# Projection units in the order values, keys, queries, Fourier, with the first value slab begun during the modulation

## The chip, the core and the metric

One core of a Trainium2 chip runs the whole program. The time is device microseconds of one execution; of three runs the median counts. TensorE (PE), VectorE (DVE), ScalarE (ACT), GpSimd (POOL) and SyncE (SP, which here only issues loads) each run a program written by hand, joined by semaphores.

## The reference

One layer over 128 context tokens and 512 latent tokens of width 1024. Only its first half matters here:

```python
sh1, sc1, gt1, sh2, sc2, gt2 = modulation(cond, w_mod, b_mod)   # einsum(silu(cond), w_mod) + b_mod
h = rmsnorm(x, g_pre_mix) * (1 + sc1) + sh1
z = jnp.einsum('bsd,de->bse', h, w_in)
q, k, v, f, ga, gf = jnp.split(z, splits, axis=-1)    # 768, 768, 768, 256, 1024, 1024 columns
# latent q and k are rotated (axial_rope); o = diff_attention(q, k, v), with cached context keys
fg = f.reshape(B, S, N_FOURIER_GROUPS, FOURIER_GROUP_DIM)
fm = jnp.fft.fft2(fg, axes=(1, 3), norm='ortho').real   # over tokens and over 64 channels
merged = sigmoid(ga) * (o @ w_pa) + sigmoid(gf) * (fm @ w_pf)
```

Then follow `w_out`, a second modulated norm, and an expert-choice SwiGLU mixture of 16 experts.

## The kernel before, in words

All of SBUF is placed by hand, and the order of work on each engine is the order in which its program is written. The stages on PE: transposes of the normalised rows (`x_lat`, and the context's tile), products of the conditioning vector with the modulation weights (`mod_rows`, 16 matmuls each) and their way back into columns (`mod_T`, 4 matmuls each); the Fourier columns of the projection; 30 units of the projection; the Fourier transform; attention with the gates between its parts; the router; the experts.

**Projection.** `w_in` comes in slabs of up to 384 columns, `INP`. A unit of `UNITS` is one slab and one tile of 128 tokens (four latent tiles, one of context): 8 contraction steps of 128, three matmuls each, since every operand is a rounded high part and a remainder (`in_hi`, `in_lo`, `hT_hi`, `hT_lo`) in the rounded fp32 type. ACT rounds a slab (`in_high`, four pieces) and DVE forms the remainder (`in_low`, four pieces); `SPLIT_AT` sets at which units of the slab before this happens, two pieces each at its third and fourth unit. Results go to four PSUM banks in turn, so that a unit waits for the bank of the unit four before. DVE rotates the latent tiles of q and k out of PSUM (`rotate`); PE transposes each tile behind the next unit (`transposes`). The Fourier columns are the first four units, in plain fp32 with channels on the output's partitions (`f_part`, weights stationary, result `fT`), interleaved with the modulation.

**Row dots.** Half of the modulation vectors come from DVE alone: 24 blocks of 128 rows of `w_mod`, two dot products each (`row_dots`), from half slabs `m_half` of two blocks, two buffers. `ROW_UNITS` gives the unit at which DVE, after what it does for that unit, takes each block. DVE takes its work strictly in this order.

**Loads.** SP issues the loads in the order of `FLOW`, on one queue, and waits before each one until its buffer is free: an `in` slab waits for the last unit of the slab two before, a half slab for the dots of the half two before. What is behind a waiting load waits as well.

**Fourier transform.** Before: a channel transform of each token tile (`chan`, 10 matmuls, copies to `Gs` by DVE), then the transform over tokens, for the context (`dftc`) and the latents (`dftl`). The first gate matmuls (`gate_piece`) follow; they need `gq_hi` from ACT and `gq_lo` from DVE (`gate_low`, four pieces at this place).

## Time and profile before

| | |
|---|---|
| median of three runs | 1912.04 us (1911.52 to 1912.18) |
| span of the profiled execution, first instruction to last | 1910.2 us |
| the profiled execution's own time | not recorded apart; the median is 1.8 us above the span |
| PE busy | 1880.5 us, 98% of the span |
| DVE, ACT, POOL busy | 534.2, 298.4, 141.7 us |
| DMA | 644.66 MB, mean 337 GB/s |
| chain that ended last, by engine | PE 95%, DVE 2%, DMA 2% |

In the page, `L997` is the one helper that issues every matmul, so its groups are told apart by their tiles (`ps<-chan,fT` is the channel transform). In a timeline, a row is a run of like instructions: start, length, engine, line, operation, output and inputs, count, and in brackets the idle time before it with what ended it. Busy times of PE come from modelled ends and overlap a little from row to row, so that the distance between two starts is the better duration.

### The profile page before, as it was taken

To read this page: it belongs to the slowest core of one execution; us is meant where nothing else is said; L and a number is where in the kernel's file an instruction comes from. 1 tells how busy PE (TensorE), PEld (TensorE's weight loads), DVE (VectorE), ACT (ScalarE), POOL (GpSimd) and SP (SyncE) were. 2 spreads that over 40 slices of the span, in tenths; PEclk is the share of its full clock that TensorE was granted. 3 is DMA by queue.
4 is the path that set the end of the run, shared out by engine and by line. 5 is a ranking of instruction groups with operands and counts; after the bars stand their busy time and mean duration, and the time that the engine had idled before them with its cause. 6 is when DMAs were issued, how large, how long until landed. Compare 5 with 4: busy or idle time off the path is not lost.

```text
span 1910.2 us, 36676 instructions
## 1 busy us (share of the span) xinstructions
PE 1880.5 (98%) x16685; PEld 892.3 (47%) x16685; DVE 534.2 (28%) x971; ACT 298.4 (16%) x544; POOL 141.7 (7%) x222
## 2 busy tenths in 40 slices
PE   6999999999999999999999999999999999999998
PEld 3999888889833333333333333333333333333332
DVE  3687466656362010101101110101101110110114
ACT  4322355543310000000000000000000000000001
POOL 2000000000211000101000010101000010100004
PEclk9999999999999999999999999999999999999999
DMA  9744111123489999999999999999999999999996
GB/s 357 301 159 168 56 48 45 64 108 119 167 328 423 419 425 421 416 427 419 426 419 425 419 425 416 417 415 419 418 419 419 412 419 417 418 420 419 420 407 261
DMA packets 63011, 644.66 MB, mean 337 GB/s; under 512 B 7536, under 2 KB 10112, under 8 KB 22416
## 3 DMA queue, kind: packets, MB, share of 16 engines
q1 hardware_dynamic: 55392, 618.38, 77.9%
q0 software_dynamic: 6608, 20.85, 3.4%
q8 instruction: 131, 2.15, 0.5%
...
## 4 chain that ended last, share of the span: by engine, by line
PE 95%; DVE 2%; DMA 2%; issue 0%; POOL 0%; ACT 0%; POOLq 0%; SPq 0%; DVEq 0%; ACTq 0%
PE ps L997 93%; PE ps L1178 1%; DVE m_dump L1990 1%; DMA xn_dram<-xq 1%; DMA xe<-xn_dram,idx_g 0%; DMA m_half<-in_w_mod_rows 0%; DMA x<-in_x_sample 0%; PE ps L1005 0%; PE ps L1100 0%; PE ps L1307 0%; DVE in_lo L1966 0%; DVE Gs L2051 0%; PE ps L1201 0%; PE ps L1034 0%; POOL rsx L844 0%
## 5 line engine op out<-in xcount | busy, mean ns | idle before, releaser
L997 PE MATMUL ps<-ring,xeT 128*32 128x512 f32 (+1 forms) x9216 | 914.2, 557 | 2.1 <-DVE xeT L2330 2.1
L997 PEld LDWEIGHTS ps<-ring,xeT 128*32 128x32 f32 x9216 | 298.8, 110 | 609.7 <-issue 605.3
L997 PE MATMUL ps<-ring,hidT 128*32 128x512 f32 x3840 | 418.0, 592 | 0.0
L2427 DVE TENSOR_TENSOR hid<-sil,ps 128x768 f32<-128x768 f32 (+1 forms) x48 | 42.6, 887 | 897.6 <-ACT sil L1831 897.6
L997 PEld LDWEIGHTS ps<-ring,hidT 128*32 128x32 f32 x3840 | 124.9, 110 | 283.7 <-issue 283.7
L1831 ACT ACTIVATE sil<-ps 128x768 f32<-128x768 f32 (+1 forms) x48 | 36.3, 757 | 955.7 <-PE ps L997 955.1
L997 PE MATMUL ps<-hT_hi,gq_hi 128*128 128x320 f32 x256 | 86.5, 338 | 0.0
L997 PE MATMUL ps<-in_hi,hT_hi 128*128 128x384 f32 x240 | 82.3, 343 | 0.1
L997 PE MATMUL ps<-in_lo,hT_hi 128*128 128x384 f32 x240 | 80.5, 335 | 0.0
L997 PE MATMUL ps<-in_hi,hT_lo 128*128 128x384 f32 x240 | 80.3, 335 | 0.0
L997 PE MATMUL ps<-hT_hi,gq_lo 128*128 128x320 f32 x256 | 79.1, 309 | 0.0
L997 PE MATMUL ps<-hT_lo,gq_hi 128*128 128x320 f32 x256 | 79.0, 309 | 0.0
L925 POOL COPY idx_g<-idxT 128x1 int32 x42 | 13.7, 367 | 855.5 <-DVE xs L2409 855.5
L2440 DVE COPY yb<-ps 16x512 f32<-16x512 f32 x15 | 10.4, 696 | 190.8 <-PE ps L997 190.8
L1838 ACT ACTIVATE yr<-ps,gA 64x512 f32<-64x512 f32 x30 | 20.5, 683 | 262.2 <-PE ps L997 262.0
L1990 DVE CUSTOM_DVE_ANT_0 m_dump<-m_half,sil_row 128x1024 f32<-128x1024 f32 x48 | 58.7, 1223 | 3.1 <-DMA m_half<-in_w_mod_rows 1.6
L2073 DVE TENSOR_REDUCE negm<-ps 128x1 f32<-128x640 f32 (+1 forms) x60 | 40.2, 712 | 37.9 <-PE ps L997 37.6
L1676 ACT ACTIVATE pr<-ps,negm 128x640 f32<-128x640 f32 (+1 forms) x60 | 42.0, 705 | 53.2 <-DVE negm L2073 53.2
L876 POOL DMA_INDIRECT xe<-xn_dram,idx_g x48 | 46.6, 971 | 40.3 <-POOL idx_g L925 11.1
L997 PEld LDWEIGHTS ps<-hT_hi,gq_hi 128*128 128x128 f32 x256 | 48.2, 188 | 2.8
L997 PEld LDWEIGHTS ps<-hT_lo,gq_hi 128*128 128x128 f32 x256 | 48.3, 189 | 0.2
L997 PEld LDWEIGHTS ps<-hT_hi,gq_lo 128*128 128x128 f32 x256 | 48.1, 188 | 0.0
...
## 6 DMA issues: line engine op xcount, KB each, us to landing
ring<-in_w_gu SPq DMA_DIRECT2D x128, 2048.0 KB, 23.3
...
ring<-in_w_gu_rest SPq DMA_DIRECT2D x64, 1536.0 KB, 18.9
last_block<-in_w_dn_last SPq DMA_DIRECT2D x16, 1024.0 KB, 19.3
m_half<-in_w_mod_rows SPq DMA_DIRECT2D x12, 1024.0 KB, 5.6
in_slab<-in_w_in_blocks SPq DMA_DIRECT2D x6, 1536.0 KB, 6.5
...
```

Source lines behind the costliest of these rows:

```text
L876: pool.indirect_dma_start(xe[:, g, :], None, rows, bass.IndirectOffsetOnAxis(ap=idx_g[g][:, :], axis=0)).then_inc(done, 16)
L925: pool.tensor_copy(idx_g[g][:, :], idxT[:, g, bass.ds(e + 2, 1)]).then_inc(idxg_set, 1)
L997: return pe.matmul(out, lhsT, rhs, start=first, stop=last, **kw)
L1178: last = pe.transpose(ps[:, 4, n * P:(n + 1) * P], pr[2 * (i % 2) + 1][:, j * P:(j + 1) * P], ident)
L1676: act.activation(pr[2 * (i % 2) + c][:, 0:w], ps[:, 2 * c:2 * c + 2, :].rearrange("p b n -> p (b n)")[:, 0:w], ACT.Exp, bias=negm[:, n:n + ...
L1831: act.activation(sil[:, :, 0:GW[G]], ps[:, b:b + 3, 0:GW[G]], ACT.Silu).then_inc(sil_ready, 1)
L1838: last = act.activation(yr[0:CL, 512 * n:512 * n + 512], ps[CL * n:CL * n + CL, 3, :], ACT.Copy, scale=gA[CL * n:CL * n + CL, bass.ds(numb ...
L1990: dve.tensor_tensor_reduce(m_dump[:, :], m_half[h % 2][:, b % 2, :], sil_row[:, c, :], 1.0, 0.0, ALU.mult, ALU.add, modT[:, 4 * NMB + b, c ...
L2073: dve.tensor_reduce(negm[:, n:n + 1], ps[:, 2 * c:2 * c + 2, :].rearrange("p b n -> p (b n)")[:, 0:w], AXX, ALU.max, negate=True).then_inc ...
L2427: dve.tensor_tensor(hid[:, :, 0:n], sil[:, :, 0:n], ps[:, b:b + 3, n:2 * n], ALU.mult).then_inc(hid_ready, 1)
L2440: dve.tensor_copy(yb[CL:CT, :], ps[CL + 32:CT + 32, 4, :]).then_inc(yb_high, 1)
```

## The change

The projection's order becomes values, keys, queries, Fourier (slabs 1 to 7; units 0 to 34, five for each slab). The Fourier columns are rounded and split like the others, tokens on the output's partitions (`f_rows`), as the last five units, 256 columns wide. Units 0 to 3 (the first value slab, latents) are computed contraction step by contraction step, `first_slab`, as soon as a step's modulated rows and weights are rounded. DVE now modulates all latent rows and ACT rounds them, one contraction step at a time. The modulation slabs share two buffers, so that the third and fourth wait for the products with the first and second. The transform is over tokens first (`waves`, from `f_rows`), then over channels. Loads of `dftl`, `dftc` and `chan` move behind slab 4, those of cached keys and values to the end of `FLOW`. The diff, cut:

```diff
-
...
+        INP = [0] + 6 * [HALF] + [FW]
+        N_IN = len(INP) - 1
...
+        FLOW = [("mod", N_M1), ("half", 0), ("half", 1), ("mod", N_M1 + 1), ("in", 3), ("half", 2), ("half", 3), ("in", 4),
+                ("half", 4), ("half", 5), ("in", 5), ("half", 6), ("half", 7), ("in", 6), ("half", 8), ("half", 9), ("in", 7),
+                ("half", 10), ("half", 11)]
...
-        UNITS = [("f", 0, c, t) for t in (0, NL) for c in range(2)]
-        for n, kind in enumerate("kkqqvv"):
-            UNITS += [(kind, 1 + n, n % 2, t) for t in range(NT)]
+            return in_slab[(i + 1) % 2] if kind == "in" else slab[ROUND.index(i) % 2]
+
+        UNITS = [(kind, 1 + n, half, t)
+                 for n, (kind, half) in enumerate((("v", 0), ("v", 1), ("k", 0), ("k", 1), ("q", 0), ("q", 1), ("f", 0)))
+                 for t in range(NT)]
...
+        MOD_AT, MOD_T_AT = {4: [4], 7: [5]}, {5: [4], 8: [5]}
+        ROW_UNITS = (4, 4, 5, 5, 6, 7, 8, 9, 10, 12, 14, 15, 17, 19, 20, 22, 24, 25, 27, 29, 30, 31, 32, 33)
         ROWS_AT = {u: [b for b in range(NB) if ROW_UNITS[b] == u] for u in ROW_UNITS}
         SPLIT_AT = {}
-        for n in range(2, 7):
+        for n in range(3, N_IN + 1):
             u0 = min(u for u, x in enumerate(UNITS) if x[1] == n - 1)
             for u, piece in ((u0 + 2, 0), (u0 + 2, 1), (u0 + 3, 2), (u0 + 3, 3)):
                 SPLIT_AT.setdefault(u, []).append((n, piece))
```

The start on PE, and the transform:

```diff
+            def first_slab(k, tiles):
+                pe.wait_ge(hh_ready, k + 1)
+                pe.wait_ge(high_ready, k // 2 + 1)
+                w_hi, w_lo = in_hi[0][:, k, :], in_lo[0][:, k, :]
+                for t in tiles:
+                    mm(ps[:, bank(t), 0:HALF], hT_hi[:, k, t * P:(t + 1) * P], w_hi, k == 0, False)
+                pe.wait_ge(low_ready, k // 2 + 1)
+                for t in tiles:
+                    mm(ps[:, bank(t), 0:HALF], hT_hi[:, k, t * P:(t + 1) * P], w_lo, False, False)
+                pe.wait_ge(hl_ready, k + 1)
+                for t in tiles:
+                    last = mm(ps[:, bank(t), 0:HALF], hT_lo[:, k, t * P:(t + 1) * P], w_hi, False, k == KD - 1)
+                if k == KD - 1:
+                    last.then_inc(z_done, 1)
+
...
+            pe.wait_ge(h_even, 4)
+            pe.wait_ge(h_odd, 4)
+            first_slab(0, range(NL))
+            x_context()
+            first_slab(1, range(NL))
+            mod_rows(2)
+            first_slab(2, range(NL))
             pe.wait_ge(h_odd, 6)
-            for k in range(4):
...
             mod_T(2)
-            for k in range(1, 4):
-                f_part(1, k, 0, LAT)
             mod_rows(3)
...
+            first_slab(3, range(NL))
             mod_T(3)
...
+            for k in (4, 5):
+                first_slab(k, range(NL))
+            for t in range(NL):
+                for k in (6, 7):
+                    first_slab(k, (t,))
```

```diff
+            def waves_of(c):
                 for part in range(2):
                     n0, n1 = ((0, HC), (HC, HC + HS))[part]
                     for t in range(NL):
...
-
-            pe.wait_ge(fm_ev, 2)
+                        last = mm(ps[:, 4 + 2 * c + part, 0:n1 - n0], f_rows[:, t, c * P:(c + 1) * P], dftl[:, t, n0:n1],
+                                  t == 0, t == NL - 1)
+                    last.then_inc(g_done, 1)
...
+            def channels_of(c):
+                for part in range(2):
+                    n0, n1 = ((0, HC), (HC, HC + HS))[part]
+                    pe.wait_ge(g_ev, 2 * c + part + 1)
+                    mm(ps[:, 4 + 2 * c + part, 0:n1 - n0], chan[:, part * P:(part + 1) * P], waves[:, c, n0:n1],
+                       True, True).then_inc(fm_done, 1)
...
+            pe.wait_ge(mod_summed, NMB)
+            pe.wait_ge(t_ev, len(QK))
+            wait_unit(pe, len(UNITS) - 2)
+            waves_of(0)
+            wait_unit(pe, len(UNITS) - 1)
+            for c in range(2):
+                mm(ps[:, 1 + 2 * c, 0:2 * CTX], f_rows[:, NL, c * P:(c + 1) * P],
+                   dftc[:, :, :].rearrange("p x n -> p (x n)"), True, True).then_inc(g_done, 1)
+            waves_of(1)
+            channels_of(0)
+            for c in range(2):
+                pe.wait_ge(ctx_ev, c + 1)
+                for part in range(2):
+                    last = mm(ps[:, 1 + 2 * c, 0:CTX], chan[:, part * P:(part + 1) * P],
+                              waves_c[:, c, part * CTX:(part + 1) * CTX], part == 0, part == 1)
+                last.then_inc(fm_done, 1)
+            channels_of(1)
+
+
+            pe.wait_ge(ctx_ev, 4)
```

Part of DVE's program, and the loads of SP behind the first slabs:

```diff
+            def modulated(k):
+                dve.tensor_scalar(hT[:, k, 0:LAT], hT[:, k, 0:LAT], A1[:, 0, k:k + 1], modT[:, SH1 + k, 0:1],
+                                  ALU.mult, ALU.add).then_inc(m_ready, 1)
...
+            def in_low(n, piece):
+
+                dve.wait_ge(high_ready, 4 * (n - 1) + piece + 1)
+                k, b, w = 2 * piece, (n + 1) % 2, INP[n]
+                dve.tensor_tensor(in_lo[b][:, k:k + 2, 0:w], in_slab[b][:, k:k + 2, 0:w],
+                                  in_hi[b][:, k:k + 2, 0:w].bitcast(F32), ALU.subtract).then_inc(low_ready, 1)
...
+            scales(0)
+            dve.wait_ge(h_even, 4)
+            dve.wait_ge(h_odd, 4)
+            modulated(0)
+            modulated(1)
+            in_low(1, 0)
+            latents_low(0)
+            modulated(2)
+            latents_low(1)
+            modulated(3)
+            in_low(1, 1)
+            latents_low(2)
+            latents_low(3)
+            in_low(1, 2)
+            in_low(1, 3)
+            mod_sum(2)
+            context_low(0)
+            mod_sum(3)
+            scales(1)
+            modulated(4)
+            modulated(5)
+            latents_low(4)
+            modulated(6)
+            latents_low(5)
+            modulated(7)
+            latents_low(6)
+            latents_low(7)
+            for piece in range(4):
+                in_low(2, piece)
+            context_low(1)
```

```diff
-            g = 0
-            dve.wait_ge(scattered, 16 * NT)
...
+            dve.wait_ge(row_dot, 2 * NB)
+            for c in range(2):
+                for part in range(2):
+                    n0, n1 = ((0, HC), (HC, HC + HS))[part]
+                    dve.wait_ge(g_done, 4 * c + part + 1)
+                    dve.tensor_copy(waves[:, c, n0:n1], ps[:, 4 + 2 * c + part, 0:n1 - n0]).then_inc(g_ev, 1)
```

```diff
+            for x in FLOW:
                 load_slab(*x)
-            slab_multiplied(sp, "mod", N_M1 - 1)
-            sp.dma_start(sil_row[:, :, :].rearrange("p c n -> p (c n)"), a["cond"]).then_inc(ld_half_slab[0], 16)
-            sp.dma_start(kT[:, :, 0:P], a["ck"]).then_inc(ld_cache, 16)
...
-                if x == ("in", 2):
+                if x == ("in", 4):
                     sp.dma_start(dftl[:, :, :], a["dftl"]).then_inc(ld_dft, 16)
                     sp.dma_start(dftc[:, :, :], a["dftc"]).then_inc(ld_dft, 16)
                     sp.dma_start(chan[:, :], a["chan"]).then_inc(ld_dft, 16)
 
             slab_multiplied(sp, "mod", NMB - 1)
+            sp.dma_start(kT[:, :, 0:P], a["ck"]).then_inc(ld_cache, 16)
```

How this moves the instructions, at three places. The first is SP's queue behind the projection's fifth slab. Before, the halves follow their slab directly, and the Fourier tables stand further ahead, behind an earlier slab:

```order
L714 DMA in_slab0_167<-in_w_in_blocks 128x3072 [waits z_done]
L735 DMA dftl_80<-in_dftl 128x2052
L736 DMA dftc_82<-in_dftc 128x256
L737 DMA chan_83<-in_chan 128x256
L707 DMA slab_y_165<-in_w_mod_blocks 128x4096 [waits mrow_done]
L714 DMA in_slab1_168<-in_w_in_blocks 128x3072 [waits z_done]
L694 DMA m_half0_72<-in_w_mod_rows 128x2048 [waits row_dot]
L694 DMA m_half1_73<-in_w_mod_rows 128x2048 [waits row_dot]
L714 DMA in_slab0_167<-in_w_in_blocks 128x3072 [waits z_done]
```

After, the three Fourier tables stand between slab 4, which waits for the end of unit 9, and half slab 4:

```order
L698 DMA in_slab0_164<-in_w_in_blocks 128x3072 [waits z_done]
L677 DMA m_half0_72<-in_w_mod_rows 128x2048 [waits row_dot]
L677 DMA m_half1_73<-in_w_mod_rows 128x2048 [waits row_dot]
L698 DMA in_slab1_165<-in_w_in_blocks 128x3072 [waits z_done]
L714 DMA dftl_81<-in_dftl 128x2052
L715 DMA dftc_83<-in_dftc 128x256
L716 DMA chan_84<-in_chan 128x256
L677 DMA m_half0_72<-in_w_mod_rows 128x2048 [waits row_dot]
L677 DMA m_half1_73<-in_w_mod_rows 128x2048 [waits row_dot]
L698 DMA in_slab0_164<-in_w_in_blocks 128x3072 [waits z_done]
```

Half slab 4 (the `m_half0` behind `chan`) thus lies in the queue behind a load that waits for unit 9, and three tables. On DVE, the first dots of a half slab stood before at a unit of the context, which DVE does not rotate, behind the slab's second split. Blocks 4 and 5, at unit 13 (8 and 9 stood likewise at unit 18):

```order
L1966 TENSOR_TENSOR in_lo1_170<-in_slab1_168,in_hi1_172 128x768 [waits high_ready] x2
L1990 ISA m_dump_75,modT_235<-m_half0_72,sil_row_74 128x1024 [waits row_dot,ld_half_slab0]
L1990 ISA modT_235 128x1
L1990 ISA m_dump_75,modT_235<-m_half0_72,sil_row_74 128x1024 [waits row_dot]
L1990 ISA modT_235 128x1
L1990 ISA m_dump_75,modT_235<-m_half0_72,sil_row_74 128x1024 [waits row_dot]
L1990 ISA modT_235 128x1
L1990 ISA m_dump_75,modT_235<-m_half0_72,sil_row_74 128x1024 [waits row_dot]
L1990 ISA modT_235 128x1
L2005 TENSOR_TENSOR zr1_112<-ps,rope_110 128x384 [waits t_done,z_done]
```

Now DVE has the dots of block 8 between the rotations of unit 10 (`zr0`) and unit 11 (`zr1`), the first two key units:

```order
L2018 TENSOR_TENSOR zr0_112<-ps,rope_111 128x384 [waits z_done]
L2026 TENSOR_TENSOR zt_115<-ps,rope_111 128x12x16 x2
L2029 TENSOR_TENSOR zr0_112<-zr0_112,zt_115 128x384 [waits v_chain]
L2003 ISA m_dump_75,modT_232<-m_half0_72,sil_row_74 128x1024 [waits row_dot,ld_half_slab0]
L2003 ISA modT_232 128x1
L2003 ISA m_dump_75,modT_232<-m_half0_72,sil_row_74 128x1024 [waits row_dot]
L2003 ISA modT_232 128x1
L2018 TENSOR_TENSOR zr1_113<-ps,rope_111 128x384 [waits z_done]
L2026 TENSOR_TENSOR zt_115<-ps,rope_111 128x12x16 [waits z_dve]
L2026 TENSOR_TENSOR zt_115<-ps,rope_111 128x12x16
L2029 TENSOR_TENSOR zr1_113<-zr1_113,zt_115 128x384 [waits v_chain]
```

The rotation of unit 11 thus stands behind two dots that wait for half slab 4 (`ld_half_slab0`). The second place is the start on PE, from the second `mod_T` on; before:

```order
L1034 MATMUL ps<-par_233,mrow1_1_71 128x128 [waits mrow_ready]
L1034 MATMUL ps<-par_233,mrow1_1_71 128x128 x3
L1050 MATMUL ps<-par_233,xn_64 128x128 [waits h_even]
L1050 MATMUL ps<-par_233,xn_64 128x128 x3
L1050 MATMUL ps<-par_233,xn_64 128x128 [waits h_odd]
L1050 MATMUL ps<-par_233,xn_64 128x128 x3
L997 MATMUL ps<-hT_67,f_slab_166 128x512 [waits h_even,h_odd,ld_f]
L997 MATMUL ps<-hT_67,f_slab_166 128x512 [waits h_odd]
L997 MATMUL ps<-hT_67,f_slab_166 128x512 [waits h_even]
L997 MATMUL ps<-hT_67,f_slab_166 128x512 [waits h_odd]
L997 MATMUL ps<-slab1_162,sil_w_174 32x512 [waits mrow_ready,ld_slab1]
```

And after:

```order
L1014 MATMUL ps<-par_230,mrow1_1_71 128x128 [waits mrow_ready]
L1014 MATMUL ps<-par_230,mrow1_1_71 128x128 x3
L977 MATMUL ps<-in_hi0_168,hT_hi_69 128x384 [waits hh_ready,high_ready,h_odd,h_even]
L977 MATMUL ps<-in_hi0_168,hT_hi_69 128x384 x3
L977 MATMUL ps<-in_lo0_166,hT_hi_69 128x384 [waits low_ready]
L977 MATMUL ps<-in_lo0_166,hT_hi_69 128x384 x3
L977 MATMUL ps<-in_hi0_168,hT_lo_68 128x384 [waits hl_ready]
L977 MATMUL ps<-in_hi0_168,hT_lo_68 128x384 x3
L1031 MATMUL ps<-par_230,xn_64 128x128 [waits mod_summed]
L1031 MATMUL ps<-par_230,xn_64 128x128 x7
L977 MATMUL ps<-in_hi0_168,hT_hi_69 128x384 [waits high_ready,hh_ready]
L977 MATMUL ps<-in_hi0_168,hT_hi_69 128x384 x3
```

The context's transposes moved behind the first contraction step, and each step waits for the rounding of its rows and weights, where a step of `f_part` waited for the modulation alone. The third place is the Fourier transform on PE; before, from the last unit's end:

```order
L997 MATMUL ps<-chan_83,fT_78 128x256 [waits z_act,mod_summed,ld_dft,ld_cache]
L997 MATMUL ps<-chan_83,fT_78 128x256 x2
L997 MATMUL ps<-chan_83,fT_78 128x256 [waits g_ev] x7
L997 MATMUL ps<-dftc_82,Gs_79 128x128 [waits z_act,g_ev]
L997 MATMUL ps<-dftc_82,Gs_79 128x128 x3
L997 MATMUL ps<-dftl_80,Gs_79 128x257 x4
L997 MATMUL ps<-dftl_80,Gs_79 128x256 x4
L997 MATMUL ps<-dftl_80,Gs_79 128x257 x4
L997 MATMUL ps<-dftl_80,Gs_79 128x256 x4
L997 MATMUL ps<-kT_62,qT_61 128x128 [waits fm_ev]
L997 MATMUL ps<-kT_62,qT_61 128x128
```

And after:

```order
L977 MATMUL ps<-dftl_81,f_rows_78 128x257 [waits t_ev,mod_summed,z_act,ld_dft,ld_cache]
L977 MATMUL ps<-dftl_81,f_rows_78 128x257 x3
L977 MATMUL ps<-dftl_81,f_rows_78 128x256 x4
L977 MATMUL ps<-dftc_83,f_rows_78 128x256 [waits z_act]
L977 MATMUL ps<-dftc_83,f_rows_78 128x256
L977 MATMUL ps<-dftl_81,f_rows_78 128x257 x4
L977 MATMUL ps<-dftl_81,f_rows_78 128x256 x4
L977 MATMUL ps<-waves_79,chan_84 128x257 [waits g_ev]
L977 MATMUL ps<-waves_79,chan_84 128x256 [waits g_ev]
L977 MATMUL ps<-waves_c_80,chan_84 128x128 [waits ctx_ev]
L977 MATMUL ps<-waves_c_80,chan_84 128x128
L977 MATMUL ps<-waves_c_80,chan_84 128x128 [waits ctx_ev]
```

The transform over tokens now comes first and reads the projection's rows directly; the context's follows between its two halves, the transform over channels last, behind copies by DVE (`g_ev`) and ACT (`ctx_ev`).

## Rows read from the trace of the kernel before

**Rows 1.** The page's head.
```profile
span 1910.2 us, 36676 instructions
```

**Rows 2.** Windows: length, PE, PEld, DVE, ACT, POOL busy (count), PEclk, DMA share, GB/s.
```profile
24.97:49.83 24.86, 23.45 (x113) 11.80 (x111) 10.11 (x31) 14.15 (x23) 2.91 (x5) 1.00 0.88 335
49.83:187.12 137.29, 137.15 (x824) 132.94 (x822) 106.39 (x186) 35.32 (x60) 1.56 (x2) 1.00 0.55 207
513.00:521.00 8.00, 7.50 (x33) 7.06 (x33) 5.82 (x19) 3.58 (x8) 1.30 (x4) 0.57 0.56 233
620.00:1900.00 1280.00, 1280.00 (x12652) 411.20 (x12648) 169.84 (x224) 81.80 (x118) 91.66 (x128) 1.00 1.00 416
```

**Rows 3.** Timeline of PE to 50 us (start, length, what, idle before).
```profile
24.37 0.60 PE L1034 MATMUL ps<-par,mrow 128*128 128x128 f32 x4
24.81 1.04 PE L1050 MATMUL ps<-par,xn 128*128 128x128 f32 x8
...
30.26 1.92 PE L997 MATMUL ps<-slab,sil_w 128*32 128x512 f32 x16
...
39.03 0.60 PE L1034 MATMUL ps<-par,mrow 128*128 128x128 f32 x4
```

**Rows 4.** Timeline of DVE, the modulation of the normed rows.
```profile
25.78 1.51 DVE L1929 TENSOR_SCALAR hT<-hT,A,modT 128x512 f32<-128x512 f32 x4
...
40.45 1.68 DVE L1929 TENSOR_SCALAR hT<-hT,A,modT 128x512 f32<-128x512 f32 x4
```

**Rows 5.** Groups by form, 0 to 215 us (busy, mean ns, idle before).
```profile
L1571 ACT ACTIVATE in_hi<-in_slab 128x768 fp32r<-128x768 f32 x24 | 18.8, 836 | 1.2 <-DMA in_slab<-in_w_in_blocks 1.2
...
L1587 ACT ACTIVATE hT_hi<-hT 128x1024 fp32r<-128x1024 f32 x5 | 5.0, 1043 | 0.0
...
L1929 DVE TENSOR_SCALAR hT<-hT,A,modT 128x512 f32<-128x512 f32 x4 | 2.2, 585 | 0.1
```

**Rows 6.** The chain, 60 to 100 us: two key units on PE (start, length).
```profile
70.25 4.17 PE ps L997 x24
74.75 4.20 PE ps L997 x24
```

**Rows 7.** Timeline of DVE, a query unit's rotation and a split.
```profile
113.05 0.56 DVE L2005 TENSOR_TENSOR zr<-ps,rope 128x384 f32<-128x384 f32 x1 [0.44 <-PE ps L997]
...
114.65 1.82 DVE L1966 TENSOR_TENSOR in_lo<-in_slab,in_hi 128x768 fp32r<-128x768 f32 x2
```

**Rows 8.** The page, parts 5 and 6 (groups; DMA issues).
```profile
L1990 DVE CUSTOM_DVE_ANT_0 m_dump<-m_half,sil_row 128x1024 f32<-128x1024 f32 x48 | 58.7, 1223 | 3.1 <-DMA m_half<-in_w_mod_rows 1.6
...
m_half<-in_w_mod_rows SPq DMA_DIRECT2D x12, 1024.0 KB, 5.6
in_slab<-in_w_in_blocks SPq DMA_DIRECT2D x6, 1536.0 KB, 6.5
```

**Rows 9.** Timeline of PE, the Fourier part and the first gate matmuls.
```profile
187.12 4.48 PE L997 MATMUL ps<-chan,fT 128*128 128x256 f32 x20
192.11 1.16 PE L997 MATMUL ps<-dftc,Gs 128*128 128x128 f32 x8 [0.51 <-DVE Gs L2051]
193.11 7.09 PE L997 MATMUL ps<-dftl,Gs 128*128 128x257 f32 x32
200.13 0.49 PE L997 MATMUL ps<-kT,qT 64*128 64x128 f32 x4
...
201.09 0.31 PE L997 MATMUL ps<-hT_hi,gq_hi 128*128 128x320 f32 x1
...
204.90 0.31 PE L997 MATMUL ps<-hT_hi,gq_lo 128*128 128x320 f32 x1
```

**Rows 10.** Timeline of DVE in the Fourier part.
```profile
187.82 4.24 DVE L2051 COPY Gs<-ps 128x256 f32<-128x256 f32 x10 [8.90 <-PE ps L997]
...
192.10 2.48 DVE L2031 TENSOR_TENSOR gq_lo<-gq,gq_hi 128x512 fp32r<-128x512 f32 x4
```

**Rows 11.** Timeline of PE ahead of the clock's fall.
```profile
511.10 1.85 PE L997 MATMUL ps<-w_g,h2T 128*128 128x16 f32 x16
```

More of the change, by code:

```diff
@@ L1060, in f_part, with x_context @@
[L1060 to L1070 removed]
+            def x_context():
+                pe.wait_ge(mod_summed, 2)
+                for b in range(2):
+                    for k in range(4 * b, 4 * b + 4):
+                        last = pe.transpose(ps[:, 4 + b, (k % 4) * P:(k % 4 + 1) * P], xn[:, NL, k * P:(k + 1) * P], ident)
+                    last.then_inc(xT_ctx, 1)
@@ L1595, in condition_silu @@
+            in_high(1, 0)
+            latents_high(0)
+            latents_high(1)
+            in_high(1, 1)
+            latents_high(2)
+            context_raw()
+            latents_high(3)
+            in_high(1, 2)
+            in_high(1, 3)
+            mod_copy(2)
+            context_high(0)
+            mod_copy(3)
+            for k in range(4, KD):
+                latents_high(k)
+            for piece in range(4):
+                in_high(2, piece)
+            context_high(1)
             def condition_silu():
```

293 lines of the change are left out of this document (92 added, 201 removed).

## Prediction, on record before the changed kernel ran

> **What bounds the kernel now.** I read the page's head first: a span of 1910.2 us [rows 1], against a median of 1912.04, so that I work in the span and add 1.8. The windows by stage come next [rows 2]. In the experts (620 to 1900) PE is busy 1280.00 of 1280.00 us and the DMA share is 1.00 at 416 GB/s: nothing that ends earlier gets anything from that stage but its earlier start. In the projection, 49.83 to 187.12, PE is busy 137.15 of 137.29 us at a granted clock of 1.00, and DVE 106.39. In the start, 24.97 to 49.83, it is busy 23.45 of 24.86. So until 205 us PE is the path, and the change is worth what it takes from PE's matmuls less the idle time that it puts into PE. The DMA share of the projection is 0.55; there the loads matter only by their order.
>
> **The start.** The last `mod_T` before the gap ends at 24.37 + 0.60 = 24.97 [rows 3]. DVE's modulation begins at 25.78 [rows 4], set by the chain through that `mod_T`, which the change leaves alone. One modulated row block takes 0.585 on DVE; then ACT must round 512 columns, which no row shows: 1024 columns take 1.043 and 768 take 0.836 [rows 5], and the line through both gives 0.63. So the first product starts at 25.78 + 0.58 + 0.63, with small change 27.05: PE waits 2.1 us, where it waited 0.79 after the context's transposes.
>
> A unit of 24 matmuls takes 4.17 [rows 6], 0.1735 a matmul, so a contraction step over four tiles (12 matmuls) takes 2.08. Behind the first step stand the context's transposes (1.04) and behind the others two `mod_rows` (16 matmuls from 30.26 to 32.11, 1.85 each) and two `mod_T` (0.44 each, 39.03 to 39.47) [rows 3]. Four steps and these, 8.33 + 1.04 + 3.70 + 0.88, end at 41.0. The third and fourth modulation slab now wait for a buffer, but their products come later than in the kernel before, so I charge nothing; if a load were late, all of its delay would be on the path.
>
> The fifth step needs the second half of the modulation. Before, DVE began it at 40.45, 1.42 after the last `mod_T`'s start at 39.03 [rows 3, 4]. That `mod_T` now starts at 40.6, so the modulation starts at 42.0 and the rounded block is there at 42.0 + 0.58 + 0.63 = 43.2: a second wait of 2.2. Four more steps of 2.08 end at 51.6. Unit 4 (the context) needs the context's own rounding. ACT does it behind four pieces of the second slab (0.836 each), which begin when the last latent block is rounded, by DVE's and ACT's row lengths about 46.2; 49.5, then about 2.1 for the context's four modulations and its rounding, and 0.7 on DVE: 52.3. So unit 4 starts at about 52.3 instead of 49.83, where the projection's window begins [rows 2], **+2.5**. Below, no wait at all would make it 47.5 (−2.3); above, see the second rival.
>
> **Fewer products.** Four units are done by then, 4 × 4.17 = 16.7 less in the projection. The Fourier columns are five units of 24 matmuls, 256 wide. No rounded matmul of that width is in the trace. 384 columns take 0.1735 [rows 6]; 320 take 0.147, the distance from 201.09 to 204.90 over the 26 matmuls that stand there [rows 9]; the line through both gives 0.120 at 256, and I take it; the upper bound is the price at 320, 0.147. That is 120 × 0.120 = 14.4 (17.6 above), so **−2.3**. Their five copies on ACT lie beside PE.
>
> **The half slab.** Slab 4 can only be issued when unit 9 ends, at W = 52.3 + 6 × 4.17 + two `mod_rows` and two `mod_T` (4.6) = 81.9. Half slab 4 lands behind it and the tables: 1.57 + 1.05 + 0.26 + 1.05 = 3.9 MB, at 0.42 MB/us [rows 2] 9.4 us, and some 2 us of latency, W + 11.5. That a queue is in order is my reading; one slab alone takes 6.5 us and one half 5.6 [rows 8]. Two dots of 1.22 [rows 8] and a rotation of 1.6 (113.05 to 114.65) [rows 7] later, W + 15.6, unit 11 is rotated; PE wants to transpose it behind unit 12, at W + 3 × 4.17 and 0.3 for unit 10's transposes (the starts of two units in a row are 4.50 apart [rows 6]), W + 12.8. So PE stalls **+2.9**. Nothing is lost if the half lands by W + 8.6 (it would have, alone); if landing is slower, 5.
>
> Queued behind the dots on DVE is unit 11's rotation, then the splits; queued behind the transposes on PE is unit 13, so the stall is on the path and not given back.
>
> **Later dots.** At units 12, 17 and 22 one block's two dots (2.45) stand between the two split pairs. A pair takes 1.82 [rows 7]. DVE then ends the next slab's last remainder 0.3 to 0.5 after PE wants it, three times: **+1.0** (0 to 2). The narrow split of the Fourier slab has slack.
>
> **The transform.** Now 187.12 to 200.13 [rows 9], 13.0. These are plain fp32 products, which the trace records as two each: 16 of 257 or 256 columns are the 32 records of 7.09 us, 0.44 each; ten of 256 are the 20 of 4.48, 0.45; four of 128 are the 8 of 1.16, of which the next row's start leaves 1.0 [rows 9], 0.25 to 0.29 each. After: the same 16 (7.0), two of 256 for the context (0.9), four of 256 for the channels (1.8) and four of 128 (1.1): 10.8, **−2.2**. But `gate_low`, which ran from 192.10 beside the latents' transform, 2.48 long [rows 10], is now behind DVE's last copy of `waves`. This ends about 8.6 after the transform's begin, so the remainders are there at 11.2, the first `fmT` 0.75 later, and the gate piece that waits for it gets **+0.8** (0 to 2).
>
> **Sum.** +2.5 − 2.3 + 2.9 + 1.0 − 2.2 + 0.8 = +2.7: span 1912.9, time **1914.7**. PE's matmul work falls by some 5.5 us (1.0 in the start, 2.3, 2.2), and some 8.2 us of waits come in its place. The rest of the span shifts as it is.
>
> **Rivals.** First, half slab 4 lands early enough, since the 16 DMA engines may work on several loads at once, as the 5.6 us of a half behind other loads suggests: −2.9, **1911.8**. Against it: four loads of 3.9 MB have to share 0.42 MB/us.
>
> Second, on the slower side: the clock falls. Between 513 and 521 us the granted clock is 0.57 [rows 2], behind 16 matmuls of 16 columns that start at 511.10 [rows 11], and a fall there costs about 8 × 0.43 = 3.4 us. The start now has two gaps of 2.1 us, the first behind transposes and `mod_T` of few columns. One fall makes it **1918.1**, two 1921.5; it decides from the point at which a gap in PE is long enough. Against it: gaps of 0.79 and 0.63 us at the same places left the clock at 1.00 [rows 2]. [...]
>
> Third, 256 columns cost what 320 do: +3.2, **1917.9**. Fourth, all new waits of PE are hidden, by DVE and ACT being quicker than their rows: −2.3 in the start, −2.3 and −2.2, together −6.8, **1905.2**. Against it: the two waits of the start hang on a chain of DVE and ACT with nothing in between to take out.
>
> **How the numbers follow.** Main case 0.54 (its own range 1912.5 to 1916.5); half slab in time 0.12; clock 0.20; 320-column price 0.08; waits hidden 0.06. About 0.2% (3.8 us) is what a measurement of this kernel can tell from no change. Faster than 1908.2 is the last case and a little of the first rival, 0.07. Slower than 1915.9 are the clock, the third rival and some 0.08 of the main case, 0.36. The rest, 0.57, is no change. The range leaves out the last case and two falls of the clock: 1911.0 to 1919.0.
>
> **What would show it.** In the changed kernel's trace: PE idle for about 2.1 us twice before 44 us and 0.6 us near 52, at a granted clock of 1.00; unit 4 near 52.3; in DVE's timeline a wait for `m_half` near 86 to 93 us, and PE idle for 3 us before the transposes near 95; short waits of PE on `in_lo` at units 15, 20 and 25; Fourier units of 2.9 us; a transform of 10.8 us, with a gate piece waiting for `fmT`. I am wrong if the granted clock sinks between 25 and 52 us, if the half slab lands before the dots want it, or if DVE is so late with its remainders that PE waits at more units than these.

## Result: slower by 0.5%, and the profile after

The changed kernel took 1921.31 us (median of five, 1920.17 to 1924.19) against 1911.52 of the kernel before on the same chip: ratio 1.0051, 95% interval 1.0039 to 1.0062. Forecast were 1914.7 and a range to 1919.0. The profiled execution was the slowest of the five, 1924.19; its span is 1922.4 against 1910.2 [rows 1].

Its page and windows (length, busy times, granted clock PEclk, DMA share, GB/s), against [rows 2]:

```profile
span 1922.4 us, 36787 instructions
```

```profile
25.00:52.00 27.00, 23.19 (x128) 19.54 (x129) 17.70 (x33) 16.13 (x29) 2.91 (x5) 0.87 1.01 419
...
94.00:98.00 4.00, 3.84 (x23) 3.52 (x21) 0.00 (x0) 0.20 (x1) 0.00 (x0) 1.00 1.01 408
98.00:102.00 4.00, 0.00 (x0) 0.00 (x0) 2.33 (x3) 0.00 (x0) 0.00 (x0) 1.00 0.49 205
102.00:106.00 4.00, 2.22 (x8) 2.22 (x9) 3.27 (x11) 1.28 (x3) 0.00 (x0) 0.62 0.00 0
106.00:110.00 4.00, 4.00 (x14) 4.00 (x14) 3.96 (x5) 0.67 (x1) 0.00 (x0) 0.53 0.00 0
110.00:114.00 4.00, 4.00 (x26) 3.97 (x25) 2.90 (x8) 1.96 (x3) 0.00 (x0) 1.00 0.00 0
```

Two stretches have lost what the rest of the projection keeps, a clock of 1.00: the start (0.87), and 102 to 110 us (0.62 and 0.53), behind a window in which PE did nothing at all. What PE waited for up to 215 us, behind its first transposes, by the view of waits (line, releaser, total, times, longest):

```profile
...
PE ps L1075 <- DVE zr L2029: 5.9, 1, 5.9
PE ps L977 <- ACT hT_hi L1545: 4.4, 2, 2.3
PE ps L977 <- DVE fmT L2077: 0.7, 1, 0.7
```

The two gaps of the start are there, 4.4 us together; the stall behind the half slab is 5.9 us, twice the forecast; the gate's wait for `fmT` is 0.7. PE's timeline, against [rows 3, 6, 9] (start, length, what, idle before):

```profile
26.73 0.94 PE L977 MATMUL ps<-in_hi,hT_hi 128*128 128x384 f32 x4 [2.28 <-ACT hT_hi L1545]
...
31.29 0.95 PE L977 MATMUL ps<-in_hi,hT_hi 128*128 128x384 f32 x4
...
44.88 1.64 PE L977 MATMUL ps<-in_hi,hT_hi 128*128 128x384 f32 x4 [2.07 <-ACT hT_hi L1545]
...
48.64 0.85 PE L977 MATMUL ps<-in_hi,hT_hi 128*128 128x384 f32 x4
...
54.88 0.33 PE L977 MATMUL ps<-in_hi,hT_hi 128*128 128x384 f32 x1
...
97.51 0.34 PE L977 MATMUL ps<-in_lo,hT_hi 128*128 128x384 f32 x1
103.78 0.90 PE L1075 MATMUL ps<-par,zr 128*128 128x128 f32 x3 [5.94 <-DVE zr L2029]
...
105.12 0.52 PE L977 MATMUL ps<-in_lo,hT_hi 128*128 128x384 f32 x1
105.44 0.52 PE L977 MATMUL ps<-in_hi,hT_hi 128*128 128x384 f32 x1
...
190.09 0.28 PE L977 MATMUL ps<-in_hi,hT_lo 128*128 128x256 f32 x1
190.21 0.28 PE L977 MATMUL ps<-in_lo,hT_hi 128*128 128x256 f32 x1
...
198.61 3.62 PE L977 MATMUL ps<-dftl,f_rows 128*128 128x257 f32 x16
202.08 1.03 PE L977 MATMUL ps<-dftc,f_rows 128*128 128x256 f32 x4
...
209.12 0.49 PE L977 MATMUL ps<-kT,qT 64*128 64x128 f32 x4
210.26 0.42 PE L977 MATMUL ps<-hT_hi,gq_hi 128*128 128x320 f32 x1 [0.65 <-DVE fmT L2077]
```

The contraction step behind each gap of the start goes slowly: the first, with the context's transposes, takes 4.56 (26.73 to 31.29) for the forecast 3.1, the second 3.76 (44.88 to 48.64) for 2.08. So unit 4 starts at 54.88, not at 52.3. Unit 13's products come every 0.32 us for 0.1735 until 109.6. The Fourier columns' products are 0.12 apart, as forecast, and the transform takes 10.51, 198.61 to 209.12, for 13.0 before.

DVE's timeline says why the stall was long, and shows one thing that the prediction did not see, against [rows 7, 8]:

```profile
65.16 1.23 DVE L2003 CUSTOM_DVE_ANT_0 m_dump<-m_half,sil_row 128x1024 f32<-128x1024 f32 x1 [11.21 <-DMA ysum_dram<-zero]
...
87.72 1.23 DVE L2003 CUSTOM_DVE_ANT_0 m_dump<-m_half,sil_row 128x1024 f32<-128x1024 f32 x1
...
90.34 0.56 DVE L2029 TENSOR_TENSOR zr<-zr,zt 128x384 f32<-128x384 f32 x1
99.63 1.23 DVE L2003 CUSTOM_DVE_ANT_0 m_dump<-m_half,sil_row 128x1024 f32<-128x1024 f32 x1 [8.74 <-DMA m_half<-in_w_mod_rows]
```

The chain there (start, length, what):

```profile
85.05 0.33 SPq L698
...
86.91 12.70 DMA m_half<-in_w_mod_rows
```

The first row dot comes 11.2 us after DVE's work before it, held by the store of zeros to `ysum_dram`, since the dots write their unused products (`m_dump`) into the tile that the zeros are stored from (without that condition, in e5 below, it starts at 57.32). From 65.16 on, DVE works off eight blocks almost without a pause. Half slab 4, issued at 86.91, lands at 99.61, 14.6 us after slab 4's issue at 85.05, for a forecast of 11.5. The tables ahead of it (KB, us from issue to landing):

```profile
dftl<-in_dftl SPq DMA_DIRECT2D x1, 1026.0 KB, 9.4
...
chan<-in_chan SPq DMA_DIRECT2D x1, 128.0 KB, 9.8
```

By their issues and times to landing the loads landed in the order in which they were issued: slab 4 at 91.4, `dftl` (issued at 85.42) at 94.8, `chan` (86.37) at 96.2, half slab 4 at 99.6, half slab 5 (89.0) at 102.1. The tables' 1.3 MB took 4.8 us, the half's 1.05 MB 3.4: 0.27 and 0.31 MB/us, where the forecast went by 0.42.

A second profiled execution of the changed kernel without further edits (c1 below; called the unaltered kernel from here on) has the same causes in other shares. The waits of PE there:

```profile
...
PE ps L977 <- ACT hT_hi L1545: 4.4, 2, 2.3
PE ps L977 <- DVE in_lo L1940: 3.1, 1, 3.1
PE ps L1075 <- DVE zr L2029: 1.6, 1, 1.6
...
```

Here the zeros land later (first dot at 68.85), the split of slab 3 is late behind the pile of dots, and PE waits 3.1 us ahead of unit 10 and 1.6 us ahead of unit 11's transposes.

### The profile page after: what moved, and what is told of

Same layout as the page of the kernel before. It is cut to its first block, busy times and chain, and to the rows that moved or that the text cites. A ratio compares the mean times of both kernels' runs of the same rounds, so it can differ in the third digit from the quotient of the medians.

```text
span 1922.4 us, 36787 instructions
## 1 busy us (share of the span) xinstructions
PE 1881.7 (98%) x16733; PEld 897.2 (47%) x16733; DVE 534.9 (28%) x974; ACT 301.6 (16%) x556; POOL 142.2 (7%) x222
## 4 chain that ended last, share of the span: by engine, by line
PE 95%; DMA 2%; DVE 1%; issue 0%; POOL 0%; ACT 0%; SPq 0%; POOLq 0%; DVEq 0%; ACTq 0%
PE ps L977 93%; PE ps L1163 1%; DMA m_half<-in_w_mod_rows 1%; DMA xn_dram<-xq 1%; DMA xe<-xn_dram,idx_g 0%; PE ps L1075 0%; DMA x<-in_x_sample 0%; PE ps L985 0%; PE ps L1292 0%; PE ps L1186 0%; DVE row L2231 0%; DVE x L2234 0%; DVE m_dump L2003 0%; PE ps L1014 0%; POOL rsx L824 0%
## 5 line engine op out<-in xcount | busy, mean ns | idle before, releaser
L977 PE MATMUL ps<-in_hi,hT_hi 128*128 128x384 f32 (+1 forms) x280 | 93.2, 344 | 4.4 <-ACT hT_hi L1545 4.4
L977 PE MATMUL ps<-in_lo,hT_hi 128*128 128x384 f32 (+1 forms) x280 | 90.7, 335 | 0.0
L977 PE MATMUL ps<-in_hi,hT_lo 128*128 128x384 f32 (+1 forms) x280 | 90.7, 335 | 0.0
L2003 DVE CUSTOM_DVE_ANT_0 m_dump<-m_half,sil_row 128x1024 f32<-128x1024 f32 x48 | 58.7, 1223 | 21.4 <-DMA ysum_dram<-zero 11.2
L2452 DVE COPY yb<-ps 16x512 f32<-16x512 f32 x15 | 10.4, 695 | 190.8 <-PE ps L977 190.8
L977 PEld LDWEIGHTS ps<-in_hi,hT_hi 128*128 128x128 f32 x280 | 53.5, 193 | 8.4 <-issue 5.8
L977 PEld LDWEIGHTS ps<-in_hi,hT_lo 128*128 128x128 f32 x280 | 54.5, 195 | 0.0
L977 PEld LDWEIGHTS ps<-in_lo,hT_hi 128*128 128x128 f32 x280 | 54.0, 194 | 0.0
```

Of the source, the lines that this page charges most:

```text
L977: return pe.matmul(out, lhsT, rhs, start=first, stop=last, **kw)
L2003: dve.tensor_tensor_reduce(m_dump[:, :], m_half[h % 2][:, b % 2, :], sil_row[:, c, :], 1.0, 0.0, ALU.mult, ALU.add, modT[:, 4 * NMB + b, c ...
L2452: dve.tensor_copy(yb[CL:CT, :], ps[CL + 32:CT + 32, 4, :]).then_inc(yb_high, 1)
```

## Experiments

A ratio is a run's time over that of the kernel before on the same chip; the edits are to the changed kernel. Times in us:

| run | median | ratio (95%) |
|---|---|---|
| c0_before_again | 1910.83 | one execution |
| c1_after_again | 1920.72 | 1.0053 (1.0039 to 1.0067) |
| e1_fill_start | 1919.62 | 1.0040 (1.0026 to 1.0054) |
| e2_fill_stall | 1922.37 | 1.0057 (1.0044 to 1.0071) |
| e3_tables_later | 1916.56 | 1.0025 (1.0014 to 1.0035) |
| e4_half_first | 1918.31 | 1.0034 (1.0021 to 1.0048) |
| e5_dots_free | 1923.89 | 1.0061 (1.0047 to 1.0075) |
| e6_dots_free_half_first | 1914.51 | 1.0016 (1.0007 to 1.0025) |
| e8_all | 1910.20 | 0.9995 (0.9986 to 1.0004) |
| e9_all_fill | 1908.12 | 0.9982 (0.9973 to 0.9991) |
| e10_dots_spread | 1918.51 | 1.0037 (1.0023 to 1.0051) |
| e11_spread_start_fill | 1915.24 | 1.0013 (1.0004 to 1.0022) |

**e1, the start's gaps filled.**

```diff
             mod_T(1)
...
+            for _ in range(5):
+                mm(ps[:, 6, 0:240], xn[:, NL, 0:P], xn[:, 0, 0:240], True, True)
...
             mod_T(3)
+            for _ in range(11):
+                mm(ps[:, 7, 0:HALF], hT_hi[:, 0, 0:P], in_hi[0][:, 0, :], True, True)
```

> Sixteen products that nobody reads are put into PE's two gaps of the start (5 plain fp32 of 240 columns behind the second mod_T, 11 rounded ones of 384 behind the fourth), about as long as the gaps of 2.3 and 2.1 us; nothing is taken out. Theory, the clock: the first four groups behind each gap ran at 1.2 GHz because PE had been idle, so the granted clock is 1.00 throughout 25 to 52 us and unit 4 starts 3.2 us earlier, at 51.7 instead of 54.88; ratio to before about 1.0034. Rival, the loads: the products are slow because the DMA share is 1.01 in that stretch and operands arrive slowly; then the start is as long as it was, unit 4 at 54.9 or later, ratio 1.0051 or more.

The clock is 1.00 from 25 to 54 us; unit 4 starts at 53.80, in an execution whose first step came 1.7 us later (28.39) than in the changed kernel's profile. By itself this tells little: the gaps were left open in eight profiled executions (the changed kernel's two, e2 to e6, e10), and in four of those the window from 25 to 52 us is at 1.00 too (e2, e3, e4, e6), in four at 0.87 to 0.94. What the clock costs here these eight show: from the first step to unit 4 it is 25.4 to 25.5 us in the four at 1.00, and 25.4 in e1; 27.0 in the two at 0.94 (c1, e10); 28.1 and 28.2 in the two at 0.87 (e5 and the changed kernel's first). The mean clock of each run says more: 0.993 to 0.997 over the ten runs of the unaltered kernel, 0.996 in four of the five here and 0.997 in one; and of those ten the one at 0.993 took 1924.03 us, the two at 0.994 took 1922.95 and 1924.19, the two at 0.997 took 1917.74 and 1920.23. The median that e1 gains on the unaltered kernel is within the intervals: in sign as the theory has it, not shown in size. Further on PE still waits, 2.62 us ahead of unit 10 and 2.85 ahead of unit 11's transposes, the latter with a clock of 0.57 from 102 to 106 us.

**e2, the stall filled.**

```diff
+                if u == 12:
+                    pe.wait_ge(mod_summed, NMB)
+                    for _ in range(33):
+                        mm(ps[:, 6, 0:HALF], hT_hi[:, 0, 0:P], in_hi[b][:, 0, :], True, True)
                 if u - 1 in QK:
```

> 33 rounded products of 384 columns that nobody reads are put behind unit 12, where PE stands still for 5.9 us; the half slab comes as late as it did. Theory, the clock: unit 11's transposes start where they did, 103.8, and the 2.8 us that unit 13 lost at 1.2 GHz come back; ratio about 1.0036. Rival: the slow unit 13 comes from something else than the idle time before it; no gain, 1.0051.

The experiment missed its place: in this execution PE waited 3.28 us ahead of unit 10 already, and unit 11 was rotated at 100.95, about 1 us after PE was done with unit 12 (100.0), while the 33 products took 5.7. The clock behind them is 1.00 (102 to 112 us), the mean clock of the runs 0.997 and 0.998, like before's; but a stall of 5.9 us was not there to be filled, so the theory is not tested by it.

**e3 and e4, the loads.** In e3 the condition for the three tables is `x == ("half", 5)` for `("in", 4)`; e4 has that too, and in `FLOW`:

```diff
-... ("half", 3), ("in", 4), ("half", 4), ("half", 5), ...
+... ("half", 3), ("half", 4), ("in", 4), ("half", 5), ...
```

> The three Fourier tables are loaded behind half slab 5 and no longer ahead of half slab 4. Theory, the queue is served in order: half slab 4 lands behind 1.57 + 1.05 MB, about 8.2 us after unit 9's end (93.2 instead of 99.6), unit 11 is rotated at 97.3, the stall of 5.9 us and the 2.8 us at the low clock behind it are gone, time about 1912.4, ratio 1.0005. Rival, loads that are under way share the engines: half slabs 4 and 5 and the tables move together, half slab 4 lands when 3.7 to 5 MB are through, at 96 to 99.6; a stall of 2.3 to 5.9 us stays, ratio 1.003 to 1.005.

> Half slab 4 is loaded ahead of slab 4 (its buffer is free at about 82, unit 9 ends at 85), the tables behind half slab 5. By both theories of the queue half slab 4 has landed before the dots want it at 90.9, and the stall with its slow unit, 8.7 us, is gone: ratio 1.0005, time about 1912.4. If slab 4 comes too late for its rounding instead, a wait at unit 15 shows it, up to 2 us.

In both the stall ahead of unit 11's transposes is gone. In e3 half slab 4 lands at 91.1, 8.6 us after slab 4's issue (82.44) for the 8.2 expected, and its dots start at 93.75 without a wait. The rival was not tested by this: half slab 5 was issued at 91.0 only and the tables from 91.41 on, when half slab 4 had landed. What speaks for the order is the changed kernel's own trace: there half slab 5, the three tables and half slab 4 were under way together, and landed in the order of issue. But both keep a wait that neither expectation had, 3.71 and 3.10 us ahead of unit 10 for `in_lo`, with a clock of 0.88 from 80 to 94 us; hence 1.0025 and 1.0034 for 1.0005.

**c1 and c0, the two kernels once more.**

> The changed kernel once more, unaltered, since its profiled execution and those of the kernels with one edit differ in where PE waits: the first has no wait ahead of unit 10 and 5.9 us ahead of unit 11's transposes, the others 2.6 to 3.7 us ahead of unit 10. If the first dots start when the zeros have landed, and this moves from one execution to the next (65.2 against 67.2 to 68.0), the two waits of this execution add up to 5.5 to 7 us wherever they fall; if the earlier profile was typical, there is again one wait of about 6. Ratio 1.0045 to 1.006.

> The kernel before once more, for one look at the expert stage's first gather (7.51 us in its first profile, then no fall of the clock; 7.7 to 8.8 in nine others of changed kernels, eight of them above 7.67 with 1.7 us more from there to the end). If the gather's length moves from one execution to the next whatever the kernel, it can be 8 us here too, and the 1.7 us at the low clock follow it; if the change lengthens it by what it moves, it is again near 7.5.

c1: 4.6 us in two waits (expected 5.5 to 7), in place of one of 5.9; the zeros move from one execution to the next, and the waits with them. c0 is read below, at the gather.

**e5 and e6, the dots freed from the zeros.**

```diff
-        m_dump = at("m_dump", 106496, [P, D])
+        m_dump = [at("m_dump0", 93184, [P, D]), at("m_dump1", 106496, [P, D])]
...
                     dve.wait_ge(silu_ready, 1)
+                if b == 8:
                     dve.wait_ge(scattered, 16 * NT)
...
-                    dve.tensor_tensor_reduce(m_dump[:, :], ...
+                    dve.tensor_tensor_reduce(m_dump[b // 8 > 0][:, :], ...
```

e6 has the loads of e4 as well.

> The dots of the first eight blocks write their unused products to another place than the tile of zeros, so that the first dot no longer waits until the zeros have been stored (65 to 68 us), but for the rounded condition row alone (57.4 us); the wait for the zeros moves to block 8. Theory, the pile-up: DVE's ten dots without a pause make the split for unit 10 late; now it is done in time and the wait ahead of unit 10 (2.6 to 3.7 us, and what the clock loses behind it) is gone, while the half slab behind the tables still stops unit 11's transposes, for 5 to 6 us; ratio 1.004 to 1.005. Rival: the split for unit 10 is late by ACT or by slab 3's landing; the wait stays, ratio as it was, 1.005 to 1.006.

> Both: the dots do not wait for the zeros, half slab 4 is loaded ahead of slab 4 and the tables behind half slab 5. If the two waits between 80 and 104 us have these two causes and no third, PE is busy throughout 56 to 190 us at a clock of 1.00, and what is left against before is the start (3.5 to 5 us) less the 4.4 us of work saved in Fourier columns and transform, plus 0.65 at the gates: ratio 0.9995 to 1.001. If a third cause stands behind them (bandwidth of the loads, ACT), a wait of over 1 us stays in that stretch, ratio 1.002 or more.

e5: the wait ahead of unit 10 is gone, and the whole stall stands ahead of unit 11's transposes, 6.19 us, with a clock of 0.86 from 94 to 102 us and 0.60 from 102 to 112. The ratio is above the expected one; the profiled execution has lost the clock in the start as well (0.87). e6: PE has no wait from 53 to 190 us. Its waits behind the first transposes, up to 215 us:

```profile
...
PE ps L977 <- ACT hT_hi L1545: 4.4, 2, 2.3
PE ps L977 <- DVE fmT L2078: 0.7, 1, 0.7
PE ps L977 <- ACT vr L1594: 0.2, 1, 0.2
```

So the two waits have these two causes and no third. The transform ends at 198.04, 2.1 us ahead of before's 200.13 [rows 9], yet the span is 2.5 longer: something later takes 4.6.

**e8 and e9, the start in another order, the gates, and a fill at the gather.** On top of e6:

```diff
+            x_context()
...
             first_slab(0, range(NL))
-            x_context()
-            first_slab(1, range(NL))
             mod_rows(2)
-            first_slab(2, range(NL))
+            first_slab(1, range(NL))
...
             mod_rows(3)
-            first_slab(3, range(NL))
+            first_slab(2, range(NL))
             mod_T(3)
+            first_slab(3, range(NL))
```

ACT and DVE follow this order and take the context's rounding ahead of slab 2's; three of the four `gate_low` stand between DVE's copies of `waves`. e9 adds, ahead of the products that wait for the first gather (`x_add` 3), `first_part(0, range(KD), (2,))`:

```diff
+                for k in range(3):
+                    w = weights(("gu", 0, 0, k))
+                    for x in range(4):
+                        mm(ps[32 * x:32 * x + 32, group_bank(0) + 2, 0:2 * GW[0]], xeT[:, k, 0:32],
+                           w[:, x * 2 * GW[0]:(x + 1) * 2 * GW[0]], True, True)
                 pe.wait_ge(x_add, 3)
```

> As the one before, and in the start the context's transposes stand ahead of the first step again, the third and fourth product with the modulation weights one step earlier (the fourth step of the contraction then stands in the second gap), the context's rounding ahead of slab 2's; and three of the four remainders for the first gates stand between DVE's copies of the transform. Theory: the second gap of 2.1 us is filled with work, the first is cut to two of about 0.6, unit 4 starts near 48.5 instead of 53.4 to 54.9, the gates' 0.65 is gone: ratio 0.9965 to 0.998, faster than both kernels by more than is uncertain. Rival: loads set the start (DMA share 1.01 from 14 to 62 us); then PE waits for the modulation slabs instead, unit 4 starts at 51 or later, ratio 0.999 to 1.001.

> As the run with all edits, and twelve products of 32 x 512 that nobody reads stand where PE waits for the first gather, 2.9 us (their results are overwritten). Theory, the clock: the 80 products behind that wait take 8.8 us again instead of 10.5, and from the gather to the end it is 1348.4 instead of 1350.1; ratio 0.9986, time near 1908.5. Rival: they are slow for another reason (weights on their way): no gain, 0.9995.

PE's timeline of e8, its start and, as the last row, its products behind the first gather:

```profile
25.03 1.09 PE L1031 MATMUL ps<-par,xn 128*128 128x128 f32 x8 [0.28 <-DVE modT L1909]
27.02 0.93 PE L977 MATMUL ps<-in_hi,hT_hi 128*128 128x384 f32 x4 [0.90 <-ACT hT_hi L1545]
...
38.46 0.95 PE L977 MATMUL ps<-in_hi,hT_hi 128*128 128x384 f32 x4
...
40.78 0.96 PE L977 MATMUL ps<-in_hi,hT_hi 128*128 128x384 f32 x4
...
560.27 10.49 PE L977 MATMUL ps<-ring,xeT 128*32 128x512 f32 x80 [2.93 <-DVE xeT L2346]
```

The start has two gaps of 0.28 and 0.90 us, none behind the fourth `mod_T` (38.11), and the clock at 1.00 throughout; unit 4 starts at 49.2, for an expected 48.5. The transform ends at 194.80, 5.3 us ahead of before, of which 1.2 are left at the end of the span: that is why e8 came out at 0.9995 and not at 0.9965 to 0.998. Where the rest goes, the views of the expert stage's beginning show. The gather of the first tokens in the chain (start, length), of before's first and second profiled execution and of e8 (8.40 in the changed kernel's profile, by the same view):

```profile
554.19 7.51 DMA xe<-xn_dram,idx_g
```

```profile
553.20 7.31 DMA xe<-xn_dram,idx_g
```

```profile
550.11 8.65 DMA xe<-xn_dram,idx_g
```

and what PE does behind it, of before and of e9 (of e8 it is the last row above):

```profile
563.21 8.79 PE L997 MATMUL ps<-ring,xeT 128*32 128x512 f32 x80 [1.04 <-DVE xeT L2330]
```

```profile
559.20 8.79 PE L977 MATMUL ps<-ring,xeT 128*32 128x512 f32 x80 [0.30 <-DVE xeT L2351]
```

The granted clock there, of e8 and of e9:

```profile
560.00:571.00 11.00, 10.73 (x86) 3.12 (x90) 6.67 (x22) 1.28 (x1) 0.00 (x0) 0.84 0.82 321
```

```profile
559.00:571.00 12.00, 11.80 (x107) 3.47 (x107) 8.09 (x36) 2.09 (x2) 0.00 (x0) 1.00 0.97 385
```

The same 80 products take 8.79 us behind a wait of 1.04, 10.49 behind one of 2.93, and 8.79 again where the wait of e9 is filled with unread products. Over all executions without a fill there, they take 8.79 behind the four waits of 0.77 to 1.89 us (before's two, e1, e2) and 10.4 or 10.5 behind the eight of 1.98 to 2.93. From the gather's end (DVE's `xs` in the chain) to the program's it is 1348.4 us in both profiled executions of before, 1350.1 in eight of the ten profiled executions of the changed kernel and its variants without a fill there (1348.4 and 1348.9 in e1 and e2, whose gathers took 7.67 and 7.66), and 1348.5 in e9. With 1908.12 (0.9973 to 0.9991), e9 is faster than both kernels; against e8 its median is 2.1 us less, over eleven runs each, though on another chip (the intervals of the two ratios overlap a little). Here the traces show the clock's price, 1.6 to 1.7 us, with only the unread products added.

Of the 4.1 us that e8 loses between the transform and the end, the gather has 1.1 and the products behind it 1.7. Another 0.7 are the store that the gather waits for, of before and of e8:

```profile
542.90 11.02 DMA xn_dram<-xq
```

```profile
538.07 11.76 DMA xn_dram<-xq
```

It takes 10.9 and 11.0 in before and 11.0 to 12.3 behind the change; the remaining 0.5 are not traced. Why the gather takes 7.3 and 7.5 in before and 7.7 to 8.8 behind the change, and why the store is longer too, with the same loads issued around them, stays open.

**e10 and e11, the table of the row dots.**

```diff
-        ROW_UNITS = (4, 4, 5, 5, 6, 7, 8, 9, 10, 12, 14, 15, 17, 19, 20, 22, 24, 25, 27, 29, 30, 31, 32, 33)
+        ROW_UNITS = (4, 4, 5, 6, 9, 9, 10, 11, 14, 14, 15, 16, 19, 19, 20, 20, 21, 21, 22, 23, 24, 25, 26, 27)
```

e11 has the start, the gates and the fill of e9 besides, but neither e4's order of the loads nor e5's freed dots.

> Of the whole change only the table of the row dots is undone: the blocks stand again as before, four units earlier as all units are (4, 4, 5, 6, 9, 9, 10, 11, 14 and on), loads and their order as in the changed kernel. Theory: the two waits between 80 and 104 us come from the denser table (DVE's pile of ten dots; block 8 at unit 10 with its half slab behind the tables); with blocks 4 and 5 at unit 9 and 8 at unit 14 both are gone, PE is busy from 56 to 190 us, ratio 1.001 to 1.002 (about 1914). Rival: the tables behind slab 4 hold up slab 5 and later halves as well, or the zeros alone make the split for unit 10 late; then a wait of 1 us or more stays, 1.003 or more.

> The spread table with the start, the gates and the twelve products of the two runs named before; loads and the dots' unused products as in the changed kernel. If the waits are gone by the table alone, this is the run with all edits and the fill, without the two edits of the loads and of the dots' products: ratio 0.998 to 0.999, time 1907.5 to 1909. If these two were needed, 1.000 or more.

The waits between 80 and 104 us are gone by the table alone in e10, and others stand in their place, 4.6 us from 147 on:

```profile
147.38 0.52 PE L1075 MATMUL ps<-par,zr 128*128 128x128 f32 x3 [1.42 <-DVE zr L2029]
...
153.12 0.52 PE L1075 MATMUL ps<-par,zr 128*128 128x128 f32 x3 [1.05 <-DVE zr L2029]
154.76 0.44 PE L977 MATMUL ps<-in_hi,hT_hi 128*128 128x384 f32 x1 [1.13 <-DVE in_lo L1940]
...
164.39 0.52 PE L1075 MATMUL ps<-par,zr 128*128 128x128 f32 x3 [0.68 <-DVE zr L2029]
...
178.71 0.39 PE L977 MATMUL ps<-in_hi,hT_hi 128*128 128x256 f32 x1 [0.30 <-DVE in_lo L1940]
```

Before, the table is densest at units 23 to 25, where the values begin (24), which DVE does not rotate; in e10 the same blocks stand at 19 to 21, where the queries begin (20), and DVE is late with rotations and splits. e10's ratio is thus that of its rival, though not by its cause. e11 keeps the first three of these waits, has one of 1.32 us ahead of unit 10 and 0.47 us for a modulation slab in the start, and a clock of 0.59 from 154 to 158 us, where e10 has 1.00 behind the same three waits: 1.0013, so that the two edits of the loads and the dots are needed. The old table belongs to the old order.

## Why the prediction was wrong, point by point

The step that failed first is the half slab's stall; the clock, which the sum took at 1.00 throughout, and the sentence on the rest of the span failed beside it.

**The start.** The waits were right (2.28 and 2.07 for 2.1 and 2.2; the third, 0.6, came out at 0 to 0.3), and in e6, where the clock stays up, the first step starts at 27.03 for 27.05 and unit 4 at 52.48 for 52.3. What failed is that the sum took the clock at 1.00 there: it is the second rival, at 0.20, that came, in four of eight profiled executions with these gaps, for up to 2.7 us more. Its price of 3.4 for one fall was too high for this place: 1.6 where one fell (0.94), 2.7 where two did (0.87).

**Fewer products** was right to 0.1 us: 0.120 a product of 256 columns, and in e6, without waits, 135.05 from unit 4 to the transform (52.48 to 187.53) for 137.29. **The transform** gave −2.5 for −2.2, the gates +0.65 for +0.8.

**The half slab** is the step that failed, as a size and as a list of what waits. The sum had +2.9 (by its own terms, W + 15.6 less W + 12.8, it is 2.8). Measured are 5.9 in one execution and 4.6 in the other, to which the clock behind a stall of 5.9 adds 2.8. In the first execution the landing alone is the error: it took 14.6 us for 11.5, while PE was done with unit 12 12.8 us after unit 9's end (97.84), as forecast. That the loads ahead are the cause e3 shows: with the tables out of the way the half lands after 8.6 us. What the forecast had wrong is the rate, 0.42 MB/us for loads in a row, where the tables and the half behind them moved at 0.27 and 0.31; from 91 to 94 us, while the tables were moving, the DMA share was 0.56 to 0.73, and why stays open. In the second execution another thing counts, which the prediction did not ask: when the dots can begin. They wait for a store of zeros, behind loads that keep the DMA share at 1.00 or more to 62 us, until 65 to 69 us, so that DVE has a pile of dots in front of the split of slab 3 (e5 shows it by taking the wait away).

**Later dots** were +1.0; in the changed kernel's chain two units, 20 and 25, take 4.35 and 4.37 for 4.17, together 0.4.

**"The rest of the span shifts as it is"** failed by about 3 us: 0.65 is the gates, already counted; the longer gather and the products behind it at the low clock are the rest, and in some executions the store ahead of the gather.

**Sum, in the spans.** The first profiled execution, against the forecast +2.7: to unit 4 +5.1, from there to the transform +6.4, the transform −2.5, from its end to the program's +3.2 (the gates' 0.65 in it), together +12.2, as its span, 1922.4, has it. The second: +4.6, +3.1, −2.5 and +3.6, together +8.7, as its span, 1918.9, has it.

Of the rivals, the first (half slab in time) and the fourth (waits hidden) are out, the third (256 columns at the price of 320) too. The second came in the start, and at two places where it had not been put, the stall and the gather. By the runs here the clock fell behind both stalls of about 6 us and the 2.85 us of e1, behind two of the five waits of 2.6 to 3.7 us ahead of unit 10, behind the start's pair of gaps in four of eight, behind eight of the twelve waits for the gather (1.98 us and more, not the four up to 1.89), behind the three waits of 1.05 to 1.41 us in e11 and not behind the same three in e10, and behind neither c1's 1.6 ahead of unit 11's transposes nor e8's and e9's 0.3 and 0.9 in the start. So a gap costs the clock at some places and in some executions and not in others; what decides in between is not shown. The Trainium skill, "TensorE: Matmul & The Clock Gate", section "HAM oscillation — how this bites in real kernels", tells of a kernel whose waits between bursts of matmuls put the engine back to half rate, with the price paid at each of them, and gives a length up to which a gap should do no harm. The trace agrees that gaps cost the clock, and differs in that gaps below that length, such as the start's 2.28 and 2.07, did so in some executions.
